# An RWKV and attention layer kernel: next group's chunk products moved ahead, another place for one product, and norms with two operations a tile

**Profile.** How to read it: one execution, slowest core, us unless ns; L and a number is a source line. 1 busy time by engine, 2 the same in 40 slices (tenths; PEclk the granted TensorE clock), 3 DMA queues, 4 the chain that set the end, 5 groups by cost and what they waited for, 6 DMA issues and landing times.

```text
span 1450.1 us, 34910 instructions
## 1 busy us (share of the span) xinstructions
PE 1393.7 (96%) x11459; PEld 1332.0 (92%) x11459; DVE 996.7 (69%) x2321; ACT 680.6 (47%) x1447; POOL 494.5 (34%) x663
## 2 busy tenths in 40 slices
PE   7999999889999999999999999999999999999996
PEld 5877787778898999999999999999999999999995
DVE  5337767665499997688888888865555555555555
ACT  3456533222444666644444444444444444444444
POOL 4000021110257999866666666662000000000000
PEclk9999999999999999999999999999999999999999
DMA  3352110003133544444444444444555555455552
GB/s 121 112 157 76 60 60 4 3 10 108 68 119 104 147 139 138 146 124 120 119 123 116 122 117 122 120 142 137 148 148 152 147 150 149 147 151 148 149 148 84
DMA packets 85225, 168.70 MB, mean 116 GB/s; under 512 B 9850, under 2 KB 11402, under 8 KB 84970
## 3 DMA queue, kind: packets, MB, share of 16 engines
q1 hardware_dynamic: 85162, 167.84, 39.5%
HBM read 164.80 MB, written 2.97 MB: 116 GB/s over the span
## 4 chain that ended last, share of the span: by engine, by line
PE 80%; DVE 7%; POOL 6%; issue 4%; ACT 3%; DMA 0%; POOLq 0%; ACTq 0%; SPq 0%; DVEq 0%
PE PS L983 22%; PE PS L985 22%; PE PS L984 22%; POOL hlo L593 5%; PE PS L1378 5%; PE PS L1080 1%; DVE TT L1451 1%; PE PS L971 1%; POOL wlo L565 1%; PE PS L978 1%; DVE FSQ L1650 1%; DVE GSD L1613 1%; ACT whi L636 1%; DVE wlo L1451 1%; PE PS L1345 0%
## 5 line engine op out<-in xcount | busy, mean ns | idle before, releaser
L593 POOL TENSOR_TENSOR hlo<-hraw,hhiq 128x256 fp32r<-128x256 f32 x512 | 397.3, 785 | 134.9 <-ACT hhiq L636 132.3
L983 PE MATMUL PS<-H1h,hhiq 128*128 128x320 f32 x1024 | 343.3, 335 | 3.7 <-POOL hlo L593 2.4
L636 ACT ACTIVATE hhiq<-hraw 128x256 fp32r<-128x256 f32 x508 | 211.3, 418 | 256.7 <-PE PS L985 232.2
L985 PE MATMUL PS<-H1h,hlo 128*128 128x320 f32 x1024 | 315.4, 308 | 0.0
L984 PE MATMUL PS<-H1l,hhiq 128*128 128x320 f32 x1024 | 315.1, 308 | 0.0
L985 PE MATMUL PS<-Wh,hlo 128*128 128x320 f32 x1016 | 313.9, 309 | 0.0
L983 PEld LDWEIGHTS PS<-H1h,hhiq 128*128 128x128 f32 x1024 | 193.6, 189 | 8.3 <-POOL hlo L593 5.3
L984 PEld LDWEIGHTS PS<-H1l,hhiq 128*128 128x128 f32 x1024 | 193.4, 189 | 0.0
L985 PEld LDWEIGHTS PS<-H1h,hlo 128*128 128x128 f32 x1024 | 192.2, 188 | 0.0
L985 PEld LDWEIGHTS PS<-Wh,hlo 128*128 128x128 f32 x1016 | 190.7, 188 | 0.0
L1861 DVE TENSOR_SCALAR oh<-iotak,pair 128x128 f32<-128x128 f32 x320 | 129.1, 403 | 47.7 <-PE PS L1378 42.9
(11 more groups left out here) (322 smaller groups left out, 2575.5 us busy)
## 6 DMA issues: line engine op xcount, KB each, us to landing
hraw<-in_uT SPq DMA_DIRECT2D x256, 256.0 KB, 2.6
hraw<-in_vE SPq DMA_DIRECT2D x254, 256.0 KB, 2.6
wraw<-in_wbig SPq DMA_DIRECT2D x50, 512.0 KB, 3.3
xin<-in_xT SPq DMA_DIRECT2D x4, 336.0 KB, 4.3
out_yT<-XF SPq DMA_DIRECT2D x4, 320.0 KB
ckx<-in_ckT SPq DMA_DIRECT2D x2, 512.0 KB, 6.5
vs<-in_cv SPq DMA_DIRECT2D x1, 768.0 KB, 6.3
out_ko<-kx SPq DMA_DIRECT2D x1, 672.0 KB
```

The costliest lines, as they stand in the source:

```text
L593: nc.gpsimd.tensor_tensor(hlo[q // 2 % 4][:, cols_], hraw[q // 2 % 4][:, cols_], hhiq[q % 4][:].bitcast(F32), ALU.subtract).then_inc(s_hlo ...
L636: return nc.scalar.activation(out, in_, f, **kw)
L983: mm(out, whi_, xhi, start=start, stop=False)
L985: return mm(out, wlo_, xhi, start=False, stop=stop)
```

**Timings so far.**

| what | value |
|---|---|
| median of 3 runs | 1455.38 us |
| the profiled execution: its own time | 1452.19 us |
| the profiled execution: its span | 1450.1 us |
| TensorE matmul (PE) busy | 1393.7 us, 96% |
| VectorE (DVE) busy | 996.7 us, 69% |
| ScalarE (ACT) busy | 680.6 us, 47% |
| GpSimd (POOL) busy | 494.5 us, 34% |
| PE busy in 225 to 300 us, three stretches of 25 us | 21.86, 21.18, 22.53 us |
| PE busy in 450 to 500 us | 48.14 us |

**Computes.**

```python
h   = layernorm(x)                                    # ln_in
p   = h @ w_in                                        # RWKV-7 part and FoX (attention) part
mix = concat(rwkv7(p_r), fox(p_f)) @ w_out
h   = layernorm(alpha * h + mix)                      # ln1
h   = layernorm(alpha * h + peer(h))                  # ln2; peer: 16384 one-neuron experts, top 16 of 8 heads
def wkv_step(S, r, w, k, v, a, b):                    # the RWKV-7 state, per head 64x64
    sa = S @ a
    S  = S * w + outer(sa, b) + outer(v, k)
    return S, S @ r
```

**Change tried.** The masked products and the token-major copies of b, k and v get a second buffer. The next group's transposes and chunk products are issued within the current group's end, and VectorE's masks and first inverse of the next group stand between its state updates. The product A_ak v moves from before level 1 into it. The two norms with weights use two VectorE operations a tile in place of three, the bias going to ScalarE. The square root is used once on ScalarE at the start. The query weights get 3 more raw and 2 more high tiles, the first two query items are multiplied tile by tile as the norm delivers them, and the first two expert tiles no longer wait for the last copies of scores. Counts of filler matmuls (`hold`) go down.

```diff
-POOL_ITEMS = [*range(I_WQ + 1, N_ITEMS)]
+POOL_ITEMS = [*range(I_WQ, N_ITEMS)]
+def raw_slot(i):
+    q = i - I_WQ
+    if q < 0:
+        return i % RAWS
+    return RAWS + q % 6 if q % 6 < 3 else (I_WQ + q % 6 - 3) % RAWS
+def hi_slot(i):
+    q = i - I_WQ
+    if q < 0:
+        return i % HIS
+    return HIS + q % 4 if q % 4 < 2 else (I_WQ + q % 4 - 2) % HIS
+def ahead(i, slot):
+    return max((x for x in range(i) if slot(x) == slot(i)), default=None)
+def raw_loads(i):
...
+def chunk_bank(g, hf, x):
+    return 2 * x + hf + (4 if g else 0)
...
-        NR = g.put("NR", [P, 2, NJ, 2, CH])
-        AK = g.put("AK", [P, 2, NJ, 2, CH])
+        NR = [g.put("NR0", [P, 2, NJ, 2, CH])]
+        AK = [g.put("AK0", [P, 2, NJ, 2, CH])]
...
-        bN = g.put("bN", [P, H, HD])
-        kN = g.put("kN", [P, H, HD])
-        vN = g.put("vN", [P, H, HD])
+        bN, kN, vN = ([g.put(f"{x}N0", [P, H, HD])] for x in "bkv")
         Y1 = g.put("Y1", [P, NJ, P])
         MT = g.put("MT", [P, 2, NJ, HD])
+        NR.append(g.put("NR1", [P, 2, NJ, 2, CH]))
+        AK.append(g.put("AK1", [P, 2, NJ, 2, CH]))
+        for x, t in zip("bkv", (bN, kN, vN)):
+            t.append(g.put(f"{x}N1", [P, H, HD]))
+        assert g.pos <= att_at + 51200
         g.pos = att_at + 51200
...
+        more = Region(xm_at, xm_at + RW_TILES * TC * 4)
+        wlo += [at(f"wlo{i}", [P, D], xm_at + 4096 * (i - RAWS), F32R) for i in range(RAWS, RAWS + 3)]
+        raw += [more.put(f"wraw{i}", [P, D]) for i in range(RAWS, RAWS + 3)]
+        whi += [more.put(f"whi{i}", [P, D], F32R) for i in range(HIS, HIS + 2)]
...
+                if ahead(i, raw_slot) is not None:
+                    sp.wait_ge(s_item, ahead(i, raw_slot) + 1)
+                if i == I_WQ:
+                    sp.wait_ge(s_mxl, NJ + NG)
+                sp.dma_start(raw[raw_slot(i)][:], wbig[i]).then_inc(s_raw[raw_slot(i)], 16)
...
+            act.wait_ge(s_onesg, 1)
+            own(A(SD[:, 0:1], ones[:, 0:1], ACT.Sqrt))
             norm_squares(0, xin, SQ0)
             whi_of(0)
             norm_root(0, SD[:])
             act.wait_ge(s_small, 80)
             A(wfh[:], wfs[:], ACT.Copy).then_inc(s_wfh, 1)
             for j in range(KT):
-                act.wait_ge(s_ln, j + 1)
-                A(hTh[:, j, :], hT[:, j, :], ACT.Copy).then_inc(s_hhi, 1)
-                if j == 0:
+                act.wait_ge(s_nr, j + 1)
+                A(hTh[:, j, :], hT[:, j, :], ACT.Identity, bias=col("ln_in_b", j)).then_inc(s_hhi, 1)
+                if j == 2:
                     whi_of(1)
             act.wait_ge(s_const, 1)
             whi_of(2)
+            whi_of(3)
+            for j in range(KT):
+                act.wait_ge(s_hlo, j + 1)
+                A(hT[:, j, :], hT[:, j, :], ACT.Identity, bias=col("ln_in_b", j)).then_inc(s_ht, 1)
...
+                for k in ks:
+                    act.wait_ge(s_nat, 4 * gi + k + 1)
+                    src = PS[:, 6 + k % 2, :].rearrange("p (h c) -> p h c", c=HD)
+                    dst = (AX, bN[gi % 2], kN[gi % 2], vN[gi % 2])[k]
+                    A(dst[:, :, 0:HD], src, ACT.Copy).then_inc(s_natev, 1)
+            natural(0, range(4))
             for gi in range(NG):
-                for k, dst in enumerate((AX, bN, kN, vN)):
-                    act.wait_ge(s_nat, 4 * gi + k + 1)
-                    if k == 0 and gi:
-                        act.wait_ge(s_ya, gi)
-                    src = PS[:, 6 + k % 2, :].rearrange("p (h c) -> p h c", c=HD)
-                    A(dst[:, :, 0:HD], src, ACT.Copy).then_inc(s_natev, 1)
                 for hf in range(2):
                     act.wait_ge(s_tn, 2 * gi + hf + 1)
                     A(Tn[:, hf].rearrange("p j c -> p (j c)"), PS[:, 4 + hf, 0:NJ * CH], ACT.Copy).then_inc(s_tnev, 1)
-                    if hf == 0:
-                        act.wait_ge(s_akv, gi + 1)
-                        A(AX[:, :, HD:P], PS[:, 6, :].rearrange("p (h c) -> p h c", c=HD), ACT.Copy).then_inc(s_akvev, 1)
...
+                    if l == 1:
+                        act.wait_ge(s_akv, gi + 1)
+                        A(AX[:, :, HD:P], PS[:, 6, :].rearrange("p (h c) -> p h c", c=HD), ACT.Copy).then_inc(s_akvev, 1)
...
+                if gi + 1 < NG:
+                    natural(gi + 1, range(3))
                 act.wait_ge(s_ya, gi + 1)
                 A(AR[:, 0, :, P * gi:P * gi + P].rearrange("p j (c t) -> p j c t", c=2),
                   PS[:, 2:4, 0:NJ * CH].rearrange("p c (j t) -> p j c t", t=CH), ACT.Copy).then_inc(s_yaev, 1)
+                if gi + 1 < NG:
+                    natural(gi + 1, (3,))
...
+            whi_of(I_WQ + 2)
+            whi_of(I_WQ + 3)
+            for q in range(2 * PH):
                 query(q)
+                if q + 4 < 2 * PH:
+                    whi_of(I_WQ + q + 4)
                 if q >= 3 and q % 2:
                     score((q - 3) // 2)
-            query(2 * PH - 1)
...
+            def natural(gi, k):
+                tok = slice(P * gi, P * gi + P)
+                if k == 0 and gi == 0:
+                    pe.wait_ge(s_prep, 1)
+                if k == 3 and gi == 0:
+                    pe.wait_ge(s_xm, RW_TILES)
+                if k < 2 and gi:
+                    by_act, n = taken(last_in(6 + k, fills_of(5 * gi)[0]))
+                    pe.wait_ge(s_fill_act if by_act else s_fill_dve, n)
+                if k >= 2:
+                    pe.wait_ge(s_natev, 4 * gi + k - 1)
+                for j in range(NJ):
+                    t = (AR[:, 0, j, tok], BH[j][:, tok], LS[:, j, tok], xm[:, 8 + j, tok])[k]
+                    ins = nc.tensor.transpose(PS[:, 6 + k % 2, P * j:P * j + P], t, ident[:])
+                ins.then_inc(s_nat, 1)
+            def transpose_start(gi, hf):
+                pe.wait_ge(s_tt, 2 * gi + hf + 1)
+                for j in range(NJ):
+                    for r in CHUNKS:
+                        ins = mm(PS[r, 4 + hf, CH * j:CH * j + CH], TT[r, hf, j, :], eye2[r, :], start=True, stop=True)
+                ins.then_inc(s_tn, 1)
+            def chunk_products(gi, x):
+                if gi and x == 0:
+                    pe.wait_ge(s_zev, gi)
+                if gi and x:
+                    pe.wait_ge(s_natev, 4 * gi + 4)
+                for h in range(H):
+                    j, o_ = head(h)
+                    for c in range(2):
+                        t = slice(P * gi + CH * c, P * gi + CH * c + CH)
+                        src = LS[o_:o_ + HD, j, t] if x else BH[j][o_:o_ + HD, t]
+                        out = PS[CH * c:CH * c + CH, chunk_bank(gi, h % 2, x), 2 * CH * j:2 * CH * j + 2 * CH]
+                        ins = mm(out.rearrange("p (x t) -> p x t", x=2), src, AR[o_:o_ + HD, :, j, t], start=True, stop=True)
+                ins.then_inc(s_A, 1)
+            for k in range(3):
+                natural(0, k)
+            for x in range(2):
+                chunk_products(0, x)
+            natural(0, 3)
             for gi in range(NG):
-                tok = slice(P * gi, P * gi + P)
-                def natural(k, src):
-
...
-                for k, src in enumerate("abk"):
-                    natural(k, src)
+                more = gi + 1 < NG
+                NR_, AK_, bN_, kN_, vN_ = (t[gi % 2] for t in (NR, AK, bN, kN, vN))
+                if gi == 0:
+                    hold(5, 6)
+                    transpose_start(0, 0)
+                transpose_start(gi, 1)
                 if gi:
                     pe.wait_ge(s_stt, 2 * gi)
                     pe.wait_ge(s_yev, 2 * gi)
-                for x in range(2):
-                    for h in range(H):
-                        j, o_ = head(h)
...
-                ins.then_inc(s_akv, 1)
-                transpose_start(1)
                 for l in range(1, 6):
...
+                    if l == 1:
+                        pe.wait_ge(s_Aev, 4 * gi + 4)
+                        pe.wait_ge(s_natev, 4 * gi + 4)
+                        for h in range(H):
+                            for r in CHUNKS:
+                                ins = mm(PS[r, 6, HD * h:HD * h + HD], AK_[r, h % 2, h // 2, 0, :], vN_[r, h, :], start=True, stop=True)
+                        ins.then_inc(s_akv, 1)
...
+                if more:
+                    natural(gi + 1, 0)
...
+                if more:
+                    natural(gi + 1, 1)
...
+                if more:
+                    natural(gi + 1, 2)
...
+                if more:
+                    chunk_products(gi + 1, 0)
+                    natural(gi + 1, 3)
...
+                    if more and c == 0:
+                        chunk_products(gi + 1, 1)
+                        transpose_start(gi + 1, 0)
...
-            pe.wait_ge(s_sum, KT - 1)
-            mm(PS[:, MEAN_BANK, 0:TQ], ones[:], SD[:, 0:TQ], start=True, stop=True).then_inc(s_mean, 1)
+            pe.wait_ge(s_sum, KT - 2)
+            mm(PS[:, MEAN_BANK, 0:TQ], ones[:], SD[:, 0:TQ], start=True, stop=False)
+            pe.wait_ge(s_wo, KT)
```

(172 more changed lines are left out.)

20 lines of the change are left out of this document (4 added, 16 removed).

**Predicted.** It took the RWKV stage as bound by a chain passing between engines, none full, and the experts' stage by TensorE. Savings of 9 + 6 + 2 + 3 = 20 us gave 1436 us, range 1428 to 1446 us.

**Outcome.** Faster: a run takes 1.6% less time than it did.

The changed kernel takes 1432.59 us (median of 4 runs, 1431.28 to 1434.05) against 1455.59 us before (1455.29 to 1455.98). The ratio is 0.9842, with a 95% interval of 0.9825 to 0.9859, so the change saves 23.0 us. The profiled executions differ by a little less: spans of 1450.1 and 1431.9 us, 18.2 us apart.

The account below looks back on a forecast made before the run.

Parts of the forecast that it names:

- 9 us for the recurrence: RWKV stage: transposes, copies, products and A_ak v leave the path between groups and ahead of the first level 1; 9 us.
- 3 us for the start: First norm: 1.28 us of a table load and about 2 us of shorter tile work and earlier low part.
- That what is saved ahead of the experts reaches the end: Experts' stage: bound by a nearly always busy TensorE, so whatever is saved ahead moves the end by as much.
- 1.28 us for a table load: First norm, at the start: 1.28 us of a table load is gained.
- shorter tile work and an earlier low part: First norm, at the start: these two together give about 2 us.
- about 4 us at each of two transitions between groups: Recurrence: transposes, their copies, products and A_ak v (1.15 us) come off the path, about 4 us each time.
- some 2 us in the first group: Recurrence, first group: the A_ak v product and two masks ahead of level 1 are lost, some 2 us.
- 5.19 us of masks and first inverse: Recurrence, between groups: this VectorE work remains and lengthens the state chain, where VectorE is already nearly full.
- a way to a slower kernel: In-order VectorE and TensorE queues delay the state chain, routing starves experts: about 1460 us; slower by over 0.2%, chance 0.05.
- The query part, put at 6 us: Norm 1: both first query items advance with the tiles and end near 380 instead of near 386.4; 6 us.
- 2 us for rings and early expert tiles: Query part: the deeper rings and the earlier expert tiles give about 2 us more.

**Why the prediction was right in the time and wrong in its terms.**

**Main cause.** The kernel became 23.0 us faster (1455.59 to 1432.59 us) mainly because of what was rearranged around the two norms ahead of weight products. With the first norm's weight items 1 and 3 prepared late again (low parts on VectorE, high parts on ScalarE), and nothing else, the kernel took 1440.09 us, 7.5 us more, and TensorE waited 6.2 us for low parts where the changed kernel waits 0.6 us. With the whole query part put back (small rings, the second item's low part late, fillers between the first item's tiles, the second item behind the first, expert tiles behind the last scores) it took 1438.68 us, 6.1 us more. The rebuilt recurrence, the largest part of the change, is worth 3.8 us (1436.42 us with the old one). The three sum to 17.4 us.

**The forecast of 1436 us with 1428 to 1446 us held**, in part by luck: two of its terms missed in opposite directions, 9 us for the recurrence (3.8 us measured) and 3 us for the start (7.5 us), and the 17.4 us that the parts sum to fall short of the 23.0 us measured.

**That what is saved ahead of the experts reaches the end: right.** The first expert tile came 17.7 us earlier and the span ended 18.2 us earlier.

**The start, put at 3 us, gave 7.5 us: mis-sized.** It counted 1.28 us for a table load on ScalarE, of which all but 0.3 us had run beside TensorE's variance matmuls; the reciprocal behind it started at 18.22 us, no earlier than the 17.61 us of before. For shorter tile work and an earlier low part it took 2 us together. But TensorE waited 5.7 us there for low parts, against 0.6 us after, and behind the longest wait, 3.2 us, the granted clock averaged 0.57 for 3.6 us, so that matmuls started mostly 0.43 us apart where they start 0.23 us apart at full clock. The form of the norm with two operations a tile carries little here: with that form kept and only the weight parts late, the recurrence started 0.5 us earlier than before the change, of the 7.7 us that the start gains in the traces. At norm 1 it carries 1.5 us.

**The recurrence, put at 9 us, gave 3.8 us: the step that failed.** It said that the transposes, their copies, the chunk products and the A_ak v product leave the path, about 4 us at each of two transitions between groups, and some 2 us in the first group. The first group's 2 us came (33.3 to 31.2 us from its start to the product that opens its end), and 1.05 us came behind the last group. The two transitions together gave 0.15 us in the traces in place of about 8 us (81.08 to 80.93 us). Three things kept the gain away.

- The state chain is held up. VectorE and TensorE execute in order, and next group's work stands ahead of the state updates: the transposes and chunk products did not leave the path but moved to another place on it. The updates begin 10.3 us after the group's end opens, 6.6 before. 4.8 us are saved behind them, 3.8 us given back. The prediction left 5.19 us of masks and first inverse on the path and named the hold-up as a way to a slower kernel, but gave it no price in its sum. This is read from the traces; no run takes it apart.
- The A_ak v product left the path only in the first group (0.6 us in the traces). Moved back ahead of level 1 it left the time at 1432.62 us.
- The clock fell. The change dropped the fillers that the old code issued in every group (`hold(5, 8)`) for groups 1 and 2. In the 3.5 us before level 1 TensorE was busy for 0.7 us, and the clock then stood at 0.5 for some 3 us in both groups: level 1's first products and A_ak v took 3.58 us and, with 9 fillers a group put into the idle time, 2.08 us. That kernel took 1430.40 us, 2.2 us less, and in its trace the two transitions gained 3.7 us over the kernel before the change (81.1 to 77.4 us). Without the fillers the clock fell in 7 of 10 such stretches of the profiled executions, and stayed at 1.00 in the other 3, where the group was 1.5 to 2.2 us shorter. Part of the loss is therefore chance: behind the same stretch the clock fell in one execution and not in another.

The Trainium skill says on the page TensorE: Matmul & The Clock Gate, Part 1, that a gate halves TensorE's clock according to how busy the engine has been of late; the trace agrees, with 1.00 before the idle stretch, 0.50 behind it in the 7 that fell, and 1.00 in all 4 that were filled (with 9 or 20 fillers). That the same stretch leaves it at 1.00 in 3 other cases is not explained by any run.

**The query part, put at 6 us and 2 us for rings and early expert tiles, gave 6.1 us: near in size, its mechanism mostly not.** The 6 us were to come from both first items advancing with the norm's tiles, to end some 11 us behind the reciprocal; they did end there (11.5 us). But with the second item behind the first again and all else kept, the kernel took 1433.06 us, only 0.5 us more (1.1 us in the traces), because the third item has to wait in the changed kernel: its high part is made on ScalarE only behind the norm (from 366.99 us) and its low part on GpSimd until 370.49 us. Before the change two things held up the second item at once and ended 0.2 us apart: its low part, begun only behind the norm and ready at 383.09 us, and TensorE's own work on the first item, with three fillers between its tiles, until 382.9 us. The change removed both, and how much each is worth alone is not shown.

**Open.** In the traces the three undone parts make up 7.2, 3.4 and 4.9 us, and with 2.0 us for the norms' form and some 0.7 us elsewhere they account for the 18.2 us between the spans. The medians differ by 4.8 us more: the median of before is 3.4 us above its profiled execution (1455.59 and 1452.19 us), and that of the changed kernel 1.0 us below its own (1432.59 and 1433.6 us). Why is not known; how often the clock falls in an execution is one candidate. Between the last group's closing products and the output product the changed kernel gained 1.05 us (22.34 to 21.29 us), which was not followed up.

**What to carry to other kernels.**

Before pipelining a chain, list what TensorE waits for in every stage: weight parts prepared too late at the start were worth more here (7.5 us) than rebuilding the recurrence (3.8 us). Work pulled ahead on in-order engines stands in front of the chain that it is to overlap, so count what it delays as well as what it frees. Where an engine runs fillers up to the moment at which its input comes, its wait looks short (0.2 us here) although both hold it up; look at both. When code with fillers is rearranged, look at the granted clock behind each idle stretch, in more than one execution, and size the fillers from the trace: 9 a group that fit gained 2.2 us, while 20 a group gained nothing in the trace and the kernel took 6.2 us more.

**What was not expected of the hardware.**

- A wait of TensorE can cost more than its length: the 3.2 us at the start was followed by 3.6 us at a mean clock of 0.57, in which 9 matmuls of 512 columns started mostly 0.43 us apart in place of 0.23.
- The same idle stretch does not always bring the clock down: of ten with 0.7 us of work in 3.5 us, seven were followed by a clock of 0.5 and three by 1.00.
- A float32 filler of 128 columns takes 0.24 to 0.26 us in these traces (8 took 1.98 us, 12 took 2.88 us, 6 took 1.54 us).
- In the last group the clock still fell to 0.5 for some 3 us (298.9 to 302.3 us in the changed kernel, 292.2 to 295.6 us with the fitting fillers); the kernel before showed it too, at 304.5 to 307.9 us. It was left alone.
